# The output projection of a hybrid residual block by Strassen's seven block products

## The edit

`merged @ w_o` is cut into 2 x 2 blocks (halves of tokens, channels and output columns), and seven products of half size take the place of eight. Each product is worked in units of 2 chunks of channels x 512 columns for 2 token blocks (12 matmuls); there are two halves `h` of 512 + 512 output columns, with 7 products x 4 units each: 56 units instead of 32, in a ring of 8. All 56 are loaded from `w_o`. For T1 and T3 a second transfer, issued by GpSimd, adds another block of `w_o` onto the landed one; for T2 and T4 VectorE adds two landed units. The sums of blocks of `merged` are made on VectorE (`far_differences` in the stage before, the rest in the first ten units of this one), and split into high and low on ScalarE and VectorE. VectorE combines the products from PSUM into `og`; the product W21 is accumulated in PSUM onto W11's, which ScalarE copied out first. The squares of the row norm read `og`, except the last two. The last two units are worked token block by token block, and the residual rows go by blocks 2, 3, then 0, then 1. Buffers of later stages swap places (r3 and r4), and the gains move to another region. `far_differences` is called within the gate of the fourth last channel block before the projection.

```diff
+O_UNITS, O_RING, O_BLOCKS = 56, 8, 1
...
+def out_units(h):
+
+    between = [(mat, q) for q in range(4) for mat in (T1, T2, T4)]
+    before, behind = ((W11, T3, W21), (W22,)) if h == 0 else ((W11,), (T3, W22, W21))
+    return [(mat, q) for mat in before for q in range(4)] + between + [(mat, q) for mat in behind for q in range(4)]
+
+
+OUT = [(h, mat, q) for h in range(2) for mat, q in out_units(h)]
+OUT_BANK = ({W11: 0, T3: 1, W21: 0, T1: 2, T2: 3, T4: 0, W22: 3}, {W11: 1, T1: 2, T2: 0, T4: 3, T3: 0, W22: 2, W21: 1})
...
+        og = place("og", [P, NG, BLK, W], F32, r3)
...
+        M_AT = {T1: r4, T2: r4 + FULL // 2, W22: r5}
...
+        OUT_AT = [r6, r6 + 3 * UNIT * 4] + [r_raw + s * UNIT * 4 for s in range(2)]
+        OUT_AT += [r_wlo + (U_O + s) % SLOTS * UNIT * 4 for s in range(4, O_RING)]
...
-            with sp.Fori(0, NG) as n:
-                for v in range(DC // 2):
-                    rows(At(U_O + v, n, 8), wo, 2 * v, n)
+            for j, (h, mat, q) in enumerate(OUT):
+                if j == 0:
+                    sp.wait_ge(squares_added, HC)
+                elif j == 1:
+                    sp.wait_ge(spread_done, 3)
+                elif j < 4:
+                    sp.wait_ge(lo_ready, U_O - 3 + j)
+                else:
+                    sp.wait_ge(units_done, U_O + j - O_RING + 1)
+                k, n = 2 * q + (HC if mat in (W21, W22, T2, T3, T4) else 0), 2 * h + (0 if mat in (W11, W21, T4) else 1)
+                sp.dma_start(out_raw[j % O_RING].rearrange("p (k n) -> p k n", n=W),
+                             wo[:, k:k + 2, n * W:(n + 1) * W]).then_inc(out_in[j % O_RING], 16)
...
+            for j, (h, mat, q) in enumerate(OUT):
+                if j == out_last(0, T3):
+                    pool.wait_ge(merged_ready, DC)
+                    pool.dma_start(gain_o[:], on_all(mix_post_g)).then_inc(gain_o_in, 16)
+                if mat in (T1, T3):
+                    k, n = 2 * q, 2 * h + (0 if mat == T1 else 1)
+                    pool.wait_ge(out_in[j % O_RING], out_landed(j))
+                    pool.dma_start(out_raw[j % O_RING].rearrange("p (k n) -> p k n", n=W),
+                                   w_o.rearrange("(k p) n -> p k n", p=P)[:, k:k + 2, n * W:(n + 1) * W],
+                                   accum_op=ALU.add).then_inc(out_added[j % O_RING], 16)
...
-                rows(At(U_O + 8 * n), At(T_O + 4 * n), 4 * ((n + 1) % 2), xg_hi, xg_lo, DC,
...
+            for mat, chunk, token in ((W11, 0, 0), (T3, 0, TOKH), (W21, HC, 0), (T4, HC, TOKH)):
...
+            def out_products(j, kk, b):
+
+                h, mat, q = OUT[j]
+                s, k, tok, cols = (U_O + j) % SLOTS, 2 * q + kk, slice(b * P, (b + 1) * P), slice(kk * W, (kk + 1) * W)
+                o, w_low = ps[:, 2 * OUT_BANK[h][mat] + b], out_lo[j % O_RING]
+                start, stop, onto = k == 0 and mat != W21, k == HC - 1, mat == W21
+                pe.matmul(o, out_hi[mat](k, tok), w_hi[:, s, cols], start=start, stop=False, skip_group_check=onto)
+                pe.matmul(o, out_low[mat](k, tok), w_hi[:, s, cols], start=False, stop=False, skip_group_check=onto)
+                return pe.matmul(o, out_hi[mat](k, tok), w_low[:, cols], start=False, stop=stop, skip_group_check=onto)
+
+            for j in range(O_UNITS - 2):
+                out_ready(j)
+                for kk in range(2):
+                    for b in range(2):
+                        mm = out_products(j, kk, b)
+                mm.then_inc(units_done, 1)
+            for b in range(2):
+                for j in (O_UNITS - 2, O_UNITS - 1):
+                    if b == 0:
+                        out_ready(j)
+                    for kk in range(2):
+                        mm = out_products(j, kk, b)
+                    if b == 1:
+                        mm.then_inc(units_done, 1)
+                    elif j == O_UNITS - 1:
+                        mm.then_inc(blocks_done, 1)
+
+            pe.wait_ge(out_taken, 12)
+            first_pair(U_F, x2, DC, lambda n: pe.wait_ge(x2_ready, 2 * NG + 2 * n + 2), 0, 4)
...
+            late_high(slice(0, TOKH))
+            for j in range(O_UNITS - 2):
+                step(At(U_O + j))
+                if j == 0:
+                    m_high(T2, 1)
+                if j == 1:
+                    m_high(T1, 2)
+                if j == 3:
+                    late_high(slice(TOKH, TOK))
+                    act.wait_ge(m_ready, 2)
+                    out_copy(0, W11, 3)
+                if j == 6:
+                    m_high(W22, 3)
                     load_table(ACT.Sqrt)
-                for b in range(BLK):
-                    if by_block:
-                        block_done(b, 0, U_O + 8 * NG)
-                    tile_squares(ps[:, 4 * ((n + 1) % 2) + b], b, n, Q_O + 4 * n + b)
-                    if by_block and b >= BLK - 2:
-                        act.wait_ge(row_sums_ready, b - 1)
-                        blocks = slice(0, b + 1) if b == BLK - 2 else slice(b, BLK)
-                        standard_deviation(D, row_sum[:, blocks], blocks)
+                if j == out_last(0, W21):
+                    out_copy(0, W21, 0)
+                    act.wait_ge(out_copied, 2)
+                    out_squares(0, 2)
+                if j == out_last(0, W22) + 1:
+                    act.wait_ge(out_taken, 5)
+                    out_squares(2, 6)
...
+                if j == out_last(1, T2):
+                    for n in range(NG):
+                        act.dma_start(x2[:, n], rows_of(x)[:, n]).then_inc(x_back, 16)
+                if j == out_last(1, T3) + 1:
+                    act.wait_ge(out_taken, 11)
+                    out_squares(8, 12)
...
+            def out_split(j):
+
+                raw = out_raw[j % O_RING]
+                if OUT[j][1] == T1:
+                    second, fourth = j + 1, j + 2
+                    dve.wait_ge(out_added[j % O_RING], out_added_by(j))
+                    dve.wait_ge(out_in[second % O_RING], out_landed(second))
+                    dve.tensor_tensor(out_raw[second % O_RING][:], out_raw[second % O_RING][:], raw[:], ALU.add).then_inc(out_sum_ready, 1)
+                    dve.wait_ge(out_in[fourth % O_RING], out_landed(fourth))
+                    dve.wait_ge(out_sum_ready, out_sums_made(second))
+                    dve.tensor_tensor(out_raw[fourth % O_RING][:], out_raw[fourth % O_RING][:], out_raw[second % O_RING][:],
+                                      ALU.add).then_inc(out_sum_ready, 1)
+                dve.wait_ge(hi_ready, U_O + j + 1)
+                dve.tensor_tensor(out_lo[j % O_RING][:], raw[:], as_f32(w_hi[:, (U_O + j) % SLOTS]), ALU.subtract).then_inc(lo_ready, 1)
...
+            def far_differences():
+
+                dve.wait_ge(merged_ready, HC)
+                dve.tensor_tensor(merged[:, first_half, far], merged[:, first_half, far], merged[:, first_half, near],
+                                  ALU.subtract).then_inc(far_ready, 1)
...
+            def out_sum_2():
+
+                dve.wait_ge(units_done, U_O)
+                dve.wait_ge(far_ready, 1)
+                dve.wait_ge(merged_ready, DC)
+                dve.tensor_tensor(m_raw[T2][:], merged[:, second_half, far], merged[:, first_half, far], ALU.subtract).then_inc(m_ready, 1)
...
+            def late_low(tok, k):
+
+                dve.wait_ge(m_hi_ready, k)
+                low(xg_lo[:, second_half, tok], merged[:, second_half, tok], xg_hi[:, second_half, tok], m_split)
+
+            def m_low(mat, k):
+
+                dve.wait_ge(m_hi_ready, k)
+                low(m_lo[mat][:], m_raw[mat][:], m_hi[mat][:], m_split)
...
+            def out_second(h):
+
+                dve.wait_ge(out_copied, 1 + 2 * h)
+                dve.wait_ge(units_done, U_O + out_last(h, T2) + 1)
+                dve.tensor_tensor(og_part(h, 2), out_ps(h, T2), og_part(h, 3), ALU.subtract).then_inc(out_taken, 1)
...
+            for j in range(O_UNITS - 2):
+                step(At(U_O + j))
+                if j == 0:
+                    out_sum_2()
+                if j == 1:
+                    out_sum_1()
+                if j == 2:
+                    late_low(near, 1)
+                if j == 4:
+                    m_low(T1, 3)
+                if j == 5:
+                    out_sum_3()
+                if j == 6:
+                    m_low(T2, 2)
+                if j == 7:
+                    late_low(far, 4)
+                if j == 9:
+                    m_low(W22, 5)
+                if j == out_last(0, T2):
+                    out_second(0)
+                    out_first(0)
+                if j == out_last(0, T4):
+                    out_third(0)
+                    out_fourth(0)
+                if j == out_last(0, W22):
+                    out_other(0)
+                if j == out_last(1, W11):
+                    dve.wait_ge(gain_o_in, 16)
+                if out_last(1, W11) <= j < out_last(1, W11) + 8:
```

(144 more changed lines are left out.)

166 lines of the change are left out of this document (93 added, 73 removed).

## The program it belongs to

```python
D_MODEL, SEQ, D_FF = 2048, 512, 5632     # batch 1, one layer, float32

merged = g_a * y_a + g_b * y_b                         # (512, 2048)
x = x + rmsnorm(merged @ w_o, mix_post_g)              # the output projection: (512, 2048) @ (2048, 2048)
h2 = rmsnorm(x, ffn_pre_g)
up = causal_depthwise_conv(h2 @ w_up, conv_f_w, conv_f_b)
...
f = (jax.nn.gelu(u_gate, approximate=True) * u_val) @ w_down
```

## The kernel as it stood

| | before |
|---|---|
| time, median of 3 | 2552.56 us |
| profiled execution, its span | 2549.2 us |
| TensorE busy | 2512.1 us (99%), 14276 matmuls |
| VectorE busy | 1839.5 us (72%) |
| ScalarE busy | 1021.6 us (40%) |
| moved by DMA | 418.71 MB, mean 164 GB/s |

### One profiled run, no edit

How to read it: one execution, slowest core, us unless ns; L and a number is a source line. 1 busy time by engine, 2 the same in 40 slices (tenths; PEclk the granted TensorE clock), 3 DMA queues, 4 the chain that set the end, 5 groups by cost and what they waited for, 6 DMA issues and landing times. The chain is left out here.

```text
span 2549.2 us, 36122 instructions
## 1 busy us (share of the span) xinstructions
PE 2512.1 (99%) x14276; PEld 2207.3 (87%) x14276; DVE 1839.5 (72%) x2226; ACT 1021.6 (40%) x1199; POOL 184.7 (7%) x261
## 2 busy tenths in 40 slices
PE   9999999999999999999999999999999999999998
PEld 7788888888888888899999999999987878877886
DVE  7888766653334236889899998999988787888434
ACT  5222322252223224444444444444454453455323
POOL 0000000000000000011111111111111111200000
PEclk9999999999999999999999999999999999999999
DMA  4332323233233423567777777777787777976221
GB/s 170 104 103 91 105 94 99 91 116 96 94 99 108 149 98 128 157 178 221 207 189 215 207 220 200 197 217 204 219 272 243 256 245 190 270 235 227 89 98 68
DMA packets 153554, 418.71 MB, mean 164 GB/s; under 512 B 12992, under 2 KB 46784, under 8 KB 152384
## 3 DMA queue, kind: packets, MB, share of 16 engines
q1 hardware_dynamic: 120080, 293.64, 33.6%
q0 software_dynamic: 30928, 118.50, 19.4%
q10 hardware_dynamic: 2400, 4.53, 0.5%
HBM read 379.66 MB, written 36.96 MB: 163 GB/s over the span
## 5 line engine op out<-in xcount | busy, mean ns | idle before, releaser
L1082 ACT ACTIVATE w_hi<-ring_raw 128x1024 fp32r<-128x1024 f32 x426 | 450.3, 1060 | 603.1 <-PE ps L980 389.7
L1504 DVE TENSOR_TENSOR ring_lo<-ring_raw,w_hi 128x1024 fp32r<-128x1024 f32 x426 | 518.3, 1221 | 189.8 <-ACT w_hi L1082 188.4
L1493 DVE TENSOR_TENSOR w_lo<-w_raw,w_hi 128x1024 fp32r<-128x1024 f32 x192 | 234.4, 1224 | 405.2 <-ACT w_hi L1072 404.9
L1072 ACT ACTIVATE w_hi<-w_raw 128x1024 fp32r<-128x1024 f32 x192 | 202.6, 1059 | 515.4 <-PE ps L760 366.0
L758 PE MATMUL ps<-xg_hi,w_hi 128*128 128x512 f32 x1024 | 400.7, 391 | 4.9 <-DVE w_lo L1493 3.3
L759 PE MATMUL ps<-xg_lo,w_hi 128*128 128x512 f32 x1024 | 399.1, 390 | 0.0
L760 PE MATMUL ps<-xg_hi,w_lo 128*128 128x512 f32 x1024 | 399.0, 390 | 0.0
L978 PE MATMUL ps<-s_hi,w_hi 128*128 128x256 f32 x1280 | 361.4, 282 | 2.5 <-issue 2.4
L980 PE MATMUL ps<-s_hi,ring_lo 128*128 128x256 f32 x1280 | 361.7, 283 | 0.0
L979 PE MATMUL ps<-s_lo,w_hi 128*128 128x256 f32 x1280 | 361.2, 282 | 0.0
L978 PE MATMUL ps<-xg_hi,w_hi 128*128 128x256 f32 x960 | 271.0, 282 | 2.3 <-DVE ring_lo L1504 2.3
(11 more groups left out here) (248 smaller groups left out, 4206.3 us busy)
## 6 DMA issues: line engine op xcount, KB each, us to landing
ring_raw<-in_w_up SPq DMA_DIRECT2D x200, 512.0 KB, 4.9
ring_raw<-in_w_down SPq DMA_DIRECT2D x114, 512.0 KB, 5.1
w_raw<-in_w_in SPq DMA_DIRECT2D x110, 512.0 KB, 3.3
ring_raw<-in_w_up POOLq DMA_DIRECT2D x80, 512.0 KB, 6.3
w_raw<-in_w_o SPq DMA_DIRECT2D x32, 512.0 KB, 3.6
ring_raw<-in_w_ple_gate SPq DMA_DIRECT2D x32, 512.0 KB, 3.6
xd_raw<-gx_dram POOLq DMA_DIRECT2D x14, 1024.0 KB, 11.0
gx_dram<-g_sums POOLq DMA_DIRECT2D x44, 256.0 KB, 9.1
```

What stands on the lines that cost most here:

```text
L1082: f(w_hi[:, (U_S + n) % SLOTS], raw_of(n), ACT.Copy).then_inc(hi_ready, 1)
L1493: dve.tensor_tensor(w_lo[:, s], w_raw[:, u.slot(RAW)], as_f32(w_hi[:, s]), ALU.subtract).then_inc(lo_ready, 1)
L1504: dve.tensor_tensor(low_of_unit(n), raw_of(n), as_f32(w_hi[:, (U_S + n) % SLOTS]), ALU.subtract).then_inc(lo_ready, 1)
```

## Measured

The kernel needs nearly the same time, 0.34% more.

The changed kernel takes 2560.86 us (median of 5 runs, 2557.24 to 2562.67) against 2552.56 us (median of 5 too): ratio 1.0034, 95% interval 1.0023 to 1.0046. It is about 8 us slower, where 2541 us was forecast. The profiled execution's span is 2558.9 us (2549.2 before).

The account below looks back on a forecast made before the run. TensorE was taken as the limit in the projection, with VectorE left almost no slack. 21.8 us saved, about 10 given back: 2552.6 - 12 = 2541 us, range 2531 to 2551.

Parts of the forecast that it names:

- The saving: Projection: seven products for eight take 768 matmuls to 672, all on the path, removing 96 x 0.227 = 21.8 us.
- The start of the projection: First twelve units: 33 us of matmuls against about 38 us of VectorE work, chained with ScalarE; TensorE loses 6 to 10 us.
- The adding transfers: Projection units: load 4.9, adding transfer 6.3, with sums and splits some 15 of 19 us; residual may cost 0 to 4 us.
- The end: End of the projection stage, where TensorE is idle about 2 us: stays much as it is.
- The clock: Projection: matmuls taken at the full granted clock, one every 0.227 us; no loss from a lower clock was named.
- The rival: Each of eight T1 units waits 3 us, start loses 10: 34 lost against 21.8, about 2565 us; slower given 0.08.

## Review

### Why the prediction was wrong

**The main cause.** The change did save its 96 matmuls at 0.227 us, 21.8 us. It lost more than that. TensorE stood idle 15.1 us in seven waits inside the projection, where it had not waited at all. The granted clock fell to half behind four of these waits and once more at the projection's end, which took 9.1 us of TensorE's time. And the step from the last product of the projection to the first of the up-projection grew from 5.05 to 9.7 us. In sum, from one span to the other: the projection, 152.2 us of matmuls, took 177.1 us, which is 15.1 us idle, 6.6 us of low clock and 3.2 us more (behind a wait 0.16 us of overlap with the matmul before is missing, seven times, 1.1 us; 2.1 us are not accounted for). That is 24.9 us lost there, 4.7 us more at the end, and 2.5 us behind the first product of the up-projection, 1.7 us of it low clock: 32.1 us, against 21.8 us saved and 0.4 us by which the projection began earlier. The spans differ by 9.7 us, the rest is rounding. Of the 6.6 us of low clock, 3.4 us lie ahead of the first T1 unit, where they cost nothing of their own: with the same start, kernels that ran there at half clock for less made it up by longer waits and reached that unit after the same 44.0 us. By places, the stretch up to the first T1 unit lost 11.3 us (44.0 us for 144 matmuls, 32.7 us of work), the wait at T3 and the clock behind it 8.7 us, the end and what followed 7.2 us.

**What shows it.** With nothing but the order of steps on VectorE and ScalarE altered, in three places (and TensorE's wait counts to match), the kernel took 2546.95 us, 0.49% or 12.5 us below the changed kernel and 0.15% below the kernel before. So what made the kernel slower than before, and some 12.5 of the 20 us by which the forecast was missed, was not the work that was added, but where it stood in the fixed order of two engines. It is not the whole loss: of the 21.8 us saved even this kernel keeps only about 4. With four adding transfers left out besides, the ratio went from 0.9985 to 0.9966, with intervals that just overlap. Left out alone, without any change of order, they gave back 0.25% (2553.86 us), which is clear of noise. They are a second cause, by their load on the DMA engines or by making a unit wait for two transfers in a row; which of the two is open. Each of the three orders alone gave 0.09 to 0.14%, less than the noise; that each has its part rests on the traces.

**The saving** was forecast as 96 matmuls at 0.227 us, all on the path. That held: 14180 matmuls for 14276, and 102 in 23 us where TensorE did not wait.

**The start of the projection**, where the sums of `merged` meet the weights' splits, was forecast to lose 6 to 10 us from too much VectorE work and from ScalarE waiting for sums in its order. The chain of the two engines was right, the amount of work was the lesser reason, and the size was too small. The 6.7 us of idle time (2.0, 1.8 and 2.9 us) are in the range, but the stretch up to the first T1 unit lost 11.3 us, and 1.5 us of low clock followed. The forecast set 38 us of VectorE work against 33 us of matmuls; VectorE was busy 34.5 us there and idle 9.5 us, in good part waiting for high parts from ScalarE, which itself waited for VectorE's sums (2.9 and 3.5 us a time). With the start reordered the same work on VectorE fitted into 39.9 us in place of 44.0; TensorE still waited 5.6 us, and from 833 to 855 us VectorE was busy 21.2 of 22 us, so at the end of that stretch its work is the limit.

**The adding transfers** were forecast to fit: 15 us of load, addition and splits against 19 us, by latencies of 4.9 and 6.3 us read where the DMA engines were less full, with 0 to 4 us lost. This step failed. The second half puts four T3 units right behind twelve units of T1, T2 and T4, so eight adding transfers fall into 16 units. The DMA share was 0.98 from 921 to 943 us and 1.07 from 943 to 965 us, the high parts of T3's units each waited 2.9 to 4.0 us for a transfer, and TensorE stood still 6.97 us, with 1.7 us of low clock behind. For transfers issued from 930 to 975 us the medians were 8.7 us for a load and 9.1 us for an addition, 17.8 us in a row where 11.2 had been forecast. The residual's 4 MB, which I had blamed, was issued at 950.5 us, when the last transfer that this wait hung on had landed. About half of the 6.97 us came from the order: T3's PSUM bank was freed by a step that stood behind a low part that waited for the late transfer. Taking that step earlier left 3.1 us. The Trainium skill says in "Trainium Kernel Development and Optimization", under Key Constraints, that transfers issued from different engines all run on the same 16 DMA engines and interleave; the trace agrees: loads from SyncE, additions from GpSimd and, from 950.5 us on, the residual from ScalarE made up the share of 1.07 from 943 to 965 us.

**The end** was forecast to stay as it was. This step failed too, and the diff alone would have shown it. Six residual rows of token blocks 2 and 3 (4.1 us on VectorE) were placed ahead of the sum of squares of block 0. The squares were there at 987.8 us, the sum was made at 992.9 us. With those rows moved behind, the gap was 6.0 us in place of 9.7 us and the clock did not fall; the kernel took 2556.68 us, 0.13% less by the ratios.

**The clock** was not in the sum at all. The rows before showed 1.00 in the projection, and a wait was priced at its own length. In the changed kernel another 9.1 us went at half clock behind the waits and at the longer end, of which 5.8 us were lost and 3.4 us, in the start, only took the place of waits. The Trainium skill, in "TensorE: Matmul & The Clock Gate", under "HAM oscillation — how this bites in real kernels", describes just this, a wait for data after which TensorE works at half rate and loses half of that time; the trace agrees, with 0.50 behind the 6.97 us wait and 1.7 us lost by it.

**The rival** named in the prediction, each of eight T1 units waiting 3 us, for 2565 us, had the sign and nearly the time, but another place: T1's units waited 2.9 us once and under 1 us otherwise. It was the start, T3's units, the end and the clock behind them. The chance given to a slower kernel, 0.08, was too small for a sum in which VectorE had almost no slack and every wait had been priced as if it stood alone.

### What to carry to other kernels

When matmuls are traded for vector work and transfers, add up the work of each helper engine in stretches of a few units, not over the stage, and ask of every step what stands behind it in the fixed order: a step that frees a PSUM bank or starts the chain of the next stage does not belong behind one that may wait for a transfer, or behind rows that nobody needs yet. Allow for the clock behind a wait of TensorE: here falls behind waits of 1.78 us and more took 1.4 to 3.1 us of its time each, some such waits brought none, and where VectorE and ScalarE set the pace of the next units a fall cost nothing more. In other places add it to the wait, and take the latency of a transfer from a stretch with the DMA share that the new stage will have.

### What the hardware showed that was not expected

The fall of the clock does not follow from the length of a wait alone. In the changed kernel it fell behind waits of 2.02, 1.78 and 2.85 us; with the start reordered, waits of 2.13 and 2.84 us at the same units left it at 1.00. With all orders altered the clock fell behind a wait of 2.88 us at the unit where 2.84 us had left it alone. Nor is it fixed by the program: with one and the same start, the first and second wait of about 2 us were followed by a fall at both in one kernel's profile, at the first alone in two, at the second alone in one. And it need not cost time: all four reached the first T1 unit after 44.0 us. So the 4.9 us of half clock that the reordered start shows less are not what it saved; it saved 4.1 us up to that unit by its order, and the 1.5 us of half clock behind it, which with all orders altered came back (1.7 us). Adding transfers of 512 KB landed in 6.1 us (median, up-projection) but in 9.0 us from 910 to 965 us, and plain loads in 7.1 us in place of 5.2 us.
